# A two-group diffusion layer on one core: shared front, a last expert with areas of its own, row spread by TensorE

### Which function is being tuned?

```python
mod = silu(cond) @ w_ada + b_ada               # per group; six parts of 1024: shift1 scale1 gate1 shift2 scale2 gate2
h = x * (1 + scale1) + shift1
z = h @ w_in + b_in                            # q k v o, Fourier channels, two branch gates; 16 mLSTM gate columns
A = bidirectional mLSTM(q, k, v, i, f), per-head norm, sigmoid(o), @ w_a
B = real 2-D DFT of the Fourier channels, @ w_b
x = LN(alpha * x + gate1 * ((sigmoid(g_a) * A + sigmoid(g_b) * B) @ w_out))
h2 = x * (1 + scale2) + shift2
probs = softmax(h2 @ w_router + b_router)      # 16 experts in 4 groups: best group, then the top 2 in it
y = sum over chosen e of weight_e * ((silu(h2 @ w_gate[e]) * (h2 @ w_up[e])) @ w_down[e])
x = LN(alpha * x + gate2 * y)
```

### What was edited?

It has four parts.

1. **Front.** `FIRST_ADA` keeps only blocks 0 and 2. TensorE makes slices 0 to 3 of each; VectorE makes slices 4 to 7 as sums (`partial`), and TensorE adds these over the partitions with `pick`. The other columns come as four quarter blocks (256 columns, a new array `w_ada_ends`): the first by VectorE between the lo parts, three by TensorE. x comes from a new array `x_rows` in one load. The latent slices are turned into four banks instead of two, the context slices four at a time into bank 4; from slice 4 on VectorE makes the context columns of h (`prompts`). b_ada goes to ScalarE's queue. GpSimd's loads of m0_bc, the router weights and bias wait for the lo parts. The semaphores are merged and renumbered.
2. **Routing.** `in_row`, `in_tile`, the chosen mask and two constants are written as fp32r, so the twelve products take one pass. The table copy stands ahead of the two splits.
3. **Last expert.** Its w_down is loaded into `g_raw` when the last gate split is done, and split into an area of its own (`d_end`), with `aT_end` for the last activation. The last expert's code stands behind the loop on TensorE; with one tile, ScalarE and VectorE split w_down within the step. In that step TensorE turns the last activation instead of a further tile's rows, and the gather of that further tile is gone. The last down product goes to banks 0 and 1, signals each half, and VectorE copies and ScalarE stores them half by half.
4. **Norm rows.** Eight half rows are loaded to eight partitions; TensorE spreads each over the partitions with a column of the identity, ScalarE copies the result. The last spin is 20 instead of 36.

The diff, cut to its core:

```diff
-FIRST_ADA = (0, 2, 1, 3)
+FIRST_ADA = (0, 2)
 ...  SP
-            for s in range(2):
-                first_ada(s, slice(0, KT), ada_first_full[s])
-            sp.dma_start(mod, a["b_ada"][0, :].partition_broadcast(2)).then_inc(x_loaded, 16)
-            sp.dma_start(x_sb[:, 0:NL, :], ...); sp.dma_start(x_sb[:, NL, :], ...)
-            first_ada(2, slice(0, KT), ada_first_full[2])
-            first_ada(3, slice(0, 4), ada_first_full[3]); first_ada(3, slice(4, KT), ada_end_full)
+            for s, n in enumerate(FIRST_ADA):
+                for half in range(2):
+                    cols = slice(half * 2048, half * 2048 + 2048)
+                    sp.dma_start(...ada_first[s]...[:, cols], a["w_ada_blocks"][n][:, cols]).then_inc(ada_first_full[2 * s + half], 16)
+            sp.dma_start(x_sb.rearrange("p t d -> p (t d)"), a["x_rows"]).then_inc(x_loaded, 16)
+            for s in range(4):
+                sp.dma_start(ada_end[s]..., a["w_ada_ends"][s]).then_inc(ada_end_full[s], 16)
 ...  SP, experts
+            for r, src in ((G2L, ...), (G2C, ...), (LN2G, ...), (LN2B, ...)):       # behind load_gate_up(1)
+                sp.dma_start(rows8[2 * r:2 * r + 2, :], src.rearrange("(h n) -> h n", h=2)).then_inc(rows2_loaded, 16)
-            load_down(E - 1)
             sp.wait_ge(g_lo, 2 * E)
-            for r, src in (...): sp.dma_start(rows2[:, r, :], src.partition_broadcast(P)).then_inc(rows2_loaded, 16)
+            sp.dma_start(g_raw, a["w_down_rows"][E - 1]).then_inc(wg_full, 16)
 ...  GpSimd
+            pool.wait_ge(hT_ready, KT)       # ahead of the loads of m0_bc, wr_sb, br_bc
-            with pool.Fori(1, SLOT_TILES + 1) as j:
-                with pool.If(j < last_one + 2):
+            with pool.Fori(1, SLOT_TILES) as j:
+                with pool.If(j < last_one + 1):
 ...  ScalarE
+            act.dma_start(mod, a["b_ada"][0, :].partition_broadcast(2)).then_inc(stack_loaded, 16)
+                if k < 4: A(h_tmp[k % 2][:, TL:T], bank[4][:, k * P:(k + 1) * P], ...)
+                else: act.wait_ge(h_side, k - 3)
+                if k == 5:
+                    act.wait_ge(ada_mm, 3)
+                    for f in range(2): high(1, f, first=True)
 def step(j, e, first=False, last_of_expert=False, last_of_all=False, split=False):
+                if split: split_down(e)
+                if last_of_all: aT_high(j + 1, aT_end)
+                else: rows_high(j + 1)
 def split_down(e):
+                if isinstance(e, int) and e == E - 1:
+                    act.wait_ge(u_lo, 2 * E)
+                    split_high(d_end, g_raw, wg_full, d_hi, E)
 ...  ScalarE, end
-            aT_high(last + 1); store_y(last + 1)
+            act.wait_ge(y_stored, 16 * last + 16)
+            for n in range(2):
+                act.wait_ge(end_out, n + 1)
+                act.dma_start(y_d[bass.ds(P * last, P), n * 512:n * 512 + 512], y_end[:, n * 512:n * 512 + 512]).then_inc(y_stored, 16)
+            for j in range(8):
+                act.wait_ge(rows2_mm, j + 1)
+                A(rows2[:, j // 2, (j % 2) * 512:(j % 2) * 512 + 512], bank[4 + j % 4][:, :], ACT.Copy).then_inc(rows2_out, 1)
 ...  TensorE, front
+            for s in range(2):
+                pe.wait_ge(ada_first_full[2 * s], 16)
+                for k in range(4): MM(bank[s][0:2, :], cond_k[:, k, :], ada_first[s][:, k, :], start=(k == 0), stop=False)
+            for s in range(2):
+                pe.wait_ge(ada_dve, 8 * s + 8)
+                for c in range(2): last = MM(bank[s][0:2, :], pick[:, 2 * c:2 * c + 2], ada_acc[s][c], start=False, stop=(c == 1))
+                last.then_inc(ada_mm, 1)
+            turn_mod(range(0, 4)); turn_prompts(0); turn_latents 0 to 3
+            end_ada(1, 0, 1); end_ada(2, 7, 0); two products with pick for quarter 0; turn_prompts(1); turn_latents 4, 5
+            turn_mod(range(4, 6)); end_ada(3, 7, 1); turn_latents 6, 7; turn_mod(range(6, 8)); pe.wait_ge(mcols_ready, 3)
 ...  TensorE, routing
-                last = MM(bank[7][:, 0:ROW_TILES], in_row[:, n, :], in_tile[:, n, :], ...)
+                last = MM(bank[7][:, 0:ROW_TILES], in_row_r[:, n, :], in_tile_r[:, n, :], ...)
 ...  TensorE, step: in place of turn_rows(j + 1) when last_of_all
+                    pe.wait_ge(aT_ready, j); pe.wait_ge(a_ready, j + 1); turn_a()
 ...  TensorE, end
+            with pe.If(last < lo + 1):
+                step(lo, E - 1, E - 2, last_of_all=True)
+                down(last + 1, E - 1, end=True)
             pe.wait_ge(y_out, 2 * last)
-            down(last + 1, E - 1)
+            for j in range(8):
+                if j >= 4: pe.wait_ge(rows2_out, j - 3)
+                MM(bank[4 + j % 4][:, :], ident[0:8, j:j + 1].to_broadcast([8, P]), rows8[:, :], start=True, stop=True).then_inc(rows2_mm, 1)
-            spin(36, 7)
+            spin(20, 2)
 ...  VectorE, front (dve); partial() makes one scaled slice per k and group, summed
+            for s in range(2):
+                dve.wait_ge(ada_first_full[2 * s + 1], 16)
+                partial(ada_acc[s], ada_first[s], range(4, 8), 4)
+            partial(end_acc, ada_end[0], range(0, 4), 0); h_low(0); partial(4, 6); h_low(1); partial(6, 8); h_low(2); h_low(3)
+            mod_end(0, 0); low part of wgate; mod_cols(4, 6, 2); prompts 4, 5; h_low(4); mod_end(1, 7); h_low(5)
+            mod_cols(6, 8, 3); prompts 6, 7; low(0, 0); h_low(6); h_low(7); low(1, 1)
 ...  VectorE, routing: slot_i, two small operations, then slot_tok, then the splits
-            split_low(g_hl, g_raw, g_hi, g_lo, 0, halves=(1,)); split_low(u_hl, u_raw, u_hi, u_lo, 0, halves=(0,))
             dve.wait_ge(routing_mm, 2)
             V.tensor_copy(slot_tok[:, :], bank[7][:, 0:ROW_TILES]).then_inc(table_ready, 1)
+            split_low(g_hl, ..., halves=(1,)); split_low(u_hl, ..., halves=(0,))
 ...  VectorE, last step with one tile: product; first half of split_down; aT_low(j + 1, aT_end); second half
+            for n in range(2):
+                dve.wait_ge(down_mm, last + 1 + n)
+                V.tensor_copy(y_end[:, n * 512:n * 512 + 512], bank[n][:, :]).then_inc(end_out, 1)
+            dve.wait_ge(rows2_out, 8)
```

More of the change, by code:

```diff
@@ L911, in expert @@
                         last = first_last(act, least=1)
-                    step(last, e, last_of_expert=ahead)
+                    step(last, e, last_of_expert=ahead, last_of_all=not ahead)
                 with act.If(only < lo + 1):
-                    step(lo, e, first=first, last_of_expert=ahead)
-                    split_down(e)
+                    step(lo, e, first=first, last_of_expert=ahead, last_of_all=not ahead, split=not ahead)
+                    if ahead:
+                        split_down(e)
             act.wait_ge(x1_ready, NT)
@@ new lines, in turn_latents, with turn_prompts, turn_mod @@
+                    last = turn(bank[LATENT_BANK[k % 4]][:, tt * P:(tt + 1) * P], x_sb[:, tt, k * P:(k + 1) * P])
+                last.then_inc(x_turned, 1)
+            def turn_prompts(g):
+                if g:
+                    pe.wait_ge(h_full, 4)
+                for k in range(4):
+                    turn(bank[4][:, k * P:(k + 1) * P], x_sb[:, NL, (4 * g + k) * P:(4 * g + k + 1) * P])
+            def turn_mod(ks):
+                for k in ks:
+                    for kind in range(2):
+                        n = 8 * kind + k
+                        last = turn(bank[6][:, 2 * n:2 * n + 2], mod[:, n * P:(n + 1) * P], 2)
+                last.then_inc(cols_turned, 1)
@@ new lines, in _, with end_ada @@
+            pe.wait_ge(mod_ready, 2)
+            turn_mod(range(0, 4))
+            pe.wait_ge(x_loaded, 16)
+            turn_prompts(0)
+            for k in range(4):
+                turn_latents(k)
+            def end_ada(s, b, half):
+                pe.wait_ge(ada_end_full[s], 16)
+                for k in range(KT):
+                    last = MM(bank[b][0:2, half * 256:half * 256 + 256], cond_k[:, k, :], ada_end[s][:, k, :], start=(k == 0), stop=(k == KT - 1))
+                return last
@@ new lines, in _ @@
+            end_ada(1, 0, 1)
+            end_ada(2, 7, 0)
+            pe.wait_ge(ada_dve, 32)
+            for c in range(2):
+                last = MM(bank[0][0:2, 0:256], pick[:, 2 * c:2 * c + 2], ada_acc[0][c][:, 0:256], start=(c == 0), stop=(c == 1))
+            last.then_inc(ada_mm, 1)
+            turn_prompts(1)
+            turn_latents(4)
+            turn_latents(5)
+            pe.wait_ge(mod_ready, 3)
+            pe.wait_ge(mcols_ready, 1)
+            turn_mod(range(4, 6))
+            end_ada(3, 7, 1).then_inc(ada_mm, 1)
@@ L1308, in turn_a, with down @@
                 last.then_inc(a_turned, 1)
-            def down(n, e):
+            def down(n, e, end=False):
+                aT = aT_end if end else aT_hl
+                hl = d_end if isinstance(e, int) and e == E - 1 else d_hl
                 pe.wait_ge(aT_ready, n)
```

361 lines of the change are left out of this document (213 added, 148 removed).

### Where does the old version spend its time?

How to read it: one execution, slowest core, us unless ns; L and a number is a source line. 1 busy time by engine, 2 the same in 40 slices (tenths; PEclk the granted TensorE clock), 3 DMA queues, 4 the chain that set the end, 5 groups by cost and what they waited for, 6 DMA issues and landing times.

```text
span 1204.5 us, 15558 instructions
## 1 busy us (share of the span) xinstructions
PE 1131.2 (94%) x5915; PEld 928.3 (77%) x5916; DVE 677.0 (56%) x956; ACT 475.3 (39%) x591; POOL 133.6 (11%) x125
## 2 busy tenths in 40 slices
PE   6899999999999998999899989988999999999874
PEld 1498889999999995666766668886888888788751
DVE  0499992221222116466736239673378888888628
ACT  0531222233243323312512000214478888888614
POOL 3000000000000000000002119410010221211130
PEclk9999999999999998999999999879999999999988
DMA  8644631221112540204312141414769999999743
GB/s 338 254 175 148 229 140 49 93 71 71 70 71 70 156 140 1 70 1 112 141 70 70 70 183 79 171 40 175 279 254 391 399 403 398 404 407 397 297 160 131
DMA packets 42147, 216.12 MB, mean 179 GB/s; under 512 B 3421, under 2 KB 17993, under 8 KB 30961
## 3 DMA queue, kind: packets, MB, share of 16 engines
q1 hardware_dynamic: 34917, 190.65, 41.7%
q0 software_dynamic: 4592, 15.40, 3.7%
q10 hardware_dynamic: 2592, 9.44, 1.9%
HBM read 193.92 MB, written 21.55 MB: 179 GB/s over the span
## 4 chain that ended last, share of the span: by engine, by line
PE 72%; DVE 13%; DMA 8%; ACT 4%; issue 3%; ACTq 0%; SPq 0%; POOL 0%; POOLq 0%; DVEq 0%
PE bank L952 16%; PE bank L953 16%; PE bank L954 16%; DMA z<-w_gate_rows 6%; PE bank L1233 5%; PE bank L943 3%; PE bank L972 2%; PE bank L1102 2%; DVE z L1429 2%; DVE g_hl L1729 1%; PE bank L1120 1%; PE bank L1235 1%; ACT g_hl L838 1%; PE bank L1251 1%; PE bank L1122 1%
## 5 line engine op out<-in xcount | busy, mean ns | idle before, releaser
L952 PE MATMUL bank<-hT_hi,w_hl 128*128 128x320 f32 x832 | 258.6, 311 | 1.1 <-DVE w_hl L1385 1.1
L953 PE MATMUL bank<-hT_lo,w_hl 128*128 128x320 f32 x832 | 256.5, 308 | 0.0
L954 PE MATMUL bank<-hT_hi,w_hl 128*128 128x320 f32 x832 | 255.8, 307 | 0.0
L952 PEld LDWEIGHTS bank<-hT_hi,w_hl 128*128 128x128 f32 x832 | 156.4, 188 | 7.4 <-issue 5.2
L954 PEld LDWEIGHTS bank<-hT_hi,w_hl 128*128 128x128 f32 x832 | 156.4, 188 | 0.0
L953 PEld LDWEIGHTS bank<-hT_lo,w_hl 128*128 128x128 f32 x832 | 156.3, 188 | 0.0
L1385 DVE TENSOR_TENSOR w_hl<-r,w_hl 128x1024 fp32r<-128x1024 f32 x52 | 63.5, 1222 | 138.6 <-ACT w_hl L673 138.5
L673 ACT ACTIVATE w_hl<-r 128x1024 fp32r<-128x1024 f32 x52 | 54.8, 1055 | 80.3 <-PE bank L954 80.3
L1729 DVE TENSOR_TENSOR g_hl<-z,g_hl 128x2048 fp32r<-128x2048 f32 x32 | 72.0, 2288 | 23.2 <-ACT g_hl L838 23.2
L1729 DVE TENSOR_TENSOR d_hl<-z,d_hl 128x2048 fp32r<-128x2048 f32 x32 | 71.9, 2289 | 23.1 <-ACT d_hl L838 23.1
L708 ACT ACTIVATE z<-bank,cols 128x320 f32<-128x320 f32 (+1 forms) x52 | 27.5, 529 | 121.9 <-PE bank L954 121.8
(11 more groups left out here) (334 smaller groups left out, 2028.6 us busy)
## 6 DMA issues: line engine op xcount, KB each, us to landing
z<-w_gate_rows SPq DMA_DIRECT2D x16, 2048.0 KB, 11.4
z<-w_up_rows SPq DMA_DIRECT2D x16, 2048.0 KB, 11.1
z<-w_down_rows SPq DMA_DIRECT2D x16, 2048.0 KB, 10.9
r<-w_in_blocks SPq DMA_DIRECT2D x26, 1024.0 KB, 4.8
z<-w_ada_blocks SPq DMA_DIRECT2D x8, 2048.0 KB, 7.7
y_d<-r ACTq DMA_DIRECT2D x18, 512.0 KB, 11.3
r<-w_ada_blocks SPq DMA_DIRECT2D x3, 2048.0 KB, 14.7
y_d<-zeros SPq DMA_DIRECT2D x1, 4608.0 KB, 19.3
```

The lines of the kernel that those rows point to most:

```text
L952: MM(dst, sta(0), mov(0), start=start, stop=False)
L953: MM(dst, sta(0), mov(1), start=False, stop=False)
L954: return MM(dst, sta(1), mov(0), start=False, stop=stop)
```

### How long did it take before?

| | us |
|---|---|
| median of 3 runs | 1204.89 (1204.47 to 1208.51) |
| the profiled execution's own time | 1206.22 |
| its span, first to last instruction | 1204.5 |
| TensorE busy in it | 1131.2 (94%) |
| VectorE busy | 677.0 (56%) |
| ScalarE busy | 475.3 (39%) |
| GpSimd busy | 133.6 (11%) |

### What happened to the run time?

New time over old: 0.9849, so faster.

| | us | runs |
|---|---|---|
| before, beside it | 1204.68 (1204.25 to 1208.51) | 4 |
| after | 1186.51 (1184.98 to 1188.29) | 4 |
| after, a second measurement | 1190.92 (1187.28 to 1192.04), before 1205.34 | 5 |

The changed kernel takes 0.9849 of the time before (95% interval 0.9823 to 0.9876), and 0.9875 (0.9852 to 0.9899) when measured again: faster by 14 to 18 us. The forecast was 1180.7, in a range of 1176.5 to 1187.0. The first median lies inside that range, the second 3.9 us above it. The direction and most of the mechanism held; some 6 to 10 us did not come. The profiled run of after took 1188.29, its span 1186.6; before's span was 1204.5.

What follows compares the result with a forecast made beforehand. TensorE's back-to-back matmuls held 72% of the chain, untouched by the change. Front 9.7, routing 2.5 and tail 12.0 sum to 24.2 us: profiled 1206.22 becomes 1182.0, less 1.3 for the median, 1180.7; range 1176.5 to 1187.

Steps and rivals of the forecast that it cites:

- The front: Modulation columns before the big projection: sharing products between VectorE and TensorE and quartering blocks brings the projection 9.7 us earlier.
- first rival: Front: TensorE drops to its lower level or pieces land 3 us late; gain about 5, total 1185.4; chance 0.13.
- The routing: One-hot products before the experts: single passes instead of two, splits moved behind the table copy; 2.5 us saved.
- The tail: Last expert through final sum: earlier w_down and stores, norm-row spread and warm passes save 12.0 us.
- the wait: Last expert: TensorE waits only 0.8 us for VectorE's product; before, it waited for the w_down split until 1149.03.
- the load: Last expert's w_down load waits only for the gate split, so is issued 11.4 us earlier, landing at 1130.8.
- the split: Last w_down's split by ScalarE and VectorE ends at 1139.6, letting the last down product follow at once.
- the branch: Last expert has one tile, so the single-tile branch runs.
- The final sum's eight passes: First two columns of the final sum: warm passes take 3.5 us instead of 5.41, 1.9 gained.
- The second rival: Tail: the branch behind the loop, row spread or late w_down holds TensorE some 4 us; total 1184.7; chance 0.08.
- The slower rival: Expert loop: w_gate loads landing 3 us later for 15 experts lose 45 us, total 1226; loads' chance 0.07, slower 0.04.
- ScalarE's table load: Tail: ScalarE's new copies need a 1.28 us table load, done before TensorE wants the fifth bank.

Runs made afterwards that it cites:

- after_again: The changed kernel unaltered, measured again beside other variants on one chip; 1190.92 us, 0.9875 of before.
- r_off: The changed kernel with two-pass float32 one-hot products and VectorE's splits ahead of the table copy, as in before; 1187.48 us, 0.9869 of before.
- two_waits: The changed kernel with two waits moved: ScalarE's before the last half stores, VectorE's splits behind GpSimd's first token-column copy; 1187.14 us, 0.9858 of before.
- full_rows: The changed kernel with the norm-row spread using 128 rows, 120 of them zeros, in place of 8; 1180.59 us, 0.9810 of before.
- full_rows_again: The changed kernel with the 128-row spread alone, measured once more as a control; 1182.41 us, 0.9817 of before.
- all_fixed: The changed kernel with the 128-row spread and both waits moved (ScalarE's half store, VectorE's splits); 1181.22 us, 0.9809 of before.
- f_off: The changed kernel with the front of before, so the new routing and tail alone; 1196.61 us, 0.9938 of before.

### Why was the prediction nearly right, and where it failed?

That the first median fell inside the range is in part luck: of the nine executions of after in the two measurements seven took more than 1187.0.

*The front*, 9.7: right, in time and in steps. The second half started at 37.81 (37.2 to 38.6 forecast; the terms, 34.8 to 36.6 and 2.2, make 37.0 to 38.8), and the pair ended at 47.99 (47.0 to 48.4). TensorE's own shift, 10.1 at the gate products, had grown to 12.9 at the routing (in_row_r at 786.11, before 798.97), so 3.2 more than VectorE's 9.7 travelled. Of the eleven traces with the new front, nine have the first of the pair's two low parts at 43.9 to 44.4, and two at 45.7 and 46.4: there TensorE ran at its lower level while it reduced VectorE's share. The stretch 20 to 30 of after and of after_again:

```profile
20.00:30.00 10.00, 7.11 (x44) 3.90 (x44) 7.88 (x20) 3.92 (x7) 0.00 (x0) 1.00 0.98 412
```

```profile
20.00:30.00 10.00, 7.38 (x31) 4.78 (x32) 6.39 (x16) 1.45 (x3) 0.00 (x0) 0.66 0.99 413
```

That is the first rival's mechanism, with a price of 2 us and not 5, in two runs of eleven. From 10 to 40 us, with the pieces of the w_ada load queued, after's stretches moved 412 to 440 GB/s, so the late landing of that rival did not come.

*The routing*, 2.5: the products' 2.6 were got (2.5 forecast), though the price of 0.224 a pass in the earlier trace rows was one of the lower clock (0.50), which I had not seen, and after's products ran largely at that level too (0.62 in their stretch): at the higher one the single passes would save an estimated 1.2, half of r_off's 2.41. Then 1.1 went into GpSimd's copy beside the split that the same edit had put there. I had listed what waits behind the splits on VectorE, and not what stands beside them. The Trainium skill, "SBUF — State Buffer", section SBUF: two separate sides, says that VectorE and GpSimd share a pair of ports which one instruction holds to its end while the other is blocked; for a VectorE instruction with two operands in SBUF, as this split has, against a GpSimd one that reads SBUF. The traces agree: the copy ended within 0.1 us of the split's end, and took 0.19 in two_waits with the split held back. A further 1.6 of the shift went in expert 0's second step (816 to 831), where the clock fell to 0.61 from 818 to 822 and had been 1.00 in the same step before. Several other traces of the new kernel have a fall there too; what decides it was not tried.

*The tail*, 12.0: the wait, the load, the split and the branch came as forecast. The last down product follows after 0.9 us of waiting for VectorE's product and none for its split; from the eighteenth copy of a token column to the first y_d gather it is 52.3 us (1086.18 to 1138.48) and was 62.5 (1098.54 to 1161.06), so 10.2 of the forecast 10.5. The final sum's eight passes took 3.45, as forecast. The step that failed is the next sentence's price: **"eight products that spread the norm rows (0.88 each ...) and 20 spins ... to about 1158.0"**. The 0.88 was read from products of 128 rows at the high level. Eight-row products are no faster, and they are not neutral: they brought the clock down. The spread took 11.55 and the spins 6.99, so VectorE came at 1155.65 and not at 1148.8 (1158.0 + 3.5, less the 12.7 of shift). These 6.9 us are, within 0.1, the difference between 12.0 and the 5.2 that the tail gave in the traces (17.9 - 12.7), and full_rows gives 6.2 of them back. The second rival had named the row spread among three things and bounded it at 4.

*The slower rival* did not come: w_gate lands in 11.2 us as a median (11.4 before), and the twelve turns of the expert loop from the sixth copy of a token column to the eighteenth take 217.5 us, against 217.0 before. These turns scatter, though: 215.3 to 217.6 over the first nine traces of after and its variants.

*ScalarE's table load* took 1.28 us (at 1135.98) as in the earlier trace rows, but I had it hidden, and it was so only in part: in full_rows TensorE waits 0.37 us for the first copy behind it, 0.60 in full_rows_again, and not at all in all_fixed, where the half stores are issued earlier.

The medians lie 14 to 18 us under before, the profiled pair 17.9. Two executions of one program, on two chips, reach the tail's first gather up to 4.4 us apart (1136.81 in full_rows, 1141.17 in full_rows_again), so some of what is missing in the second measurement may lie ahead of the tail; which steps scatter so was followed only for the front and for expert 0.

### What carries over to other kernels?

When a product's price is read from another row, its count of rows belongs to the price, not because the pass gets shorter but because a run of products with few rows can cost the clock for what follows; filling the unused rows with zeros was worth 6 us here in the traces. Dummy products that bridge a wait are right only as long as TensorE would idle: placed behind work that fills the wait they are the last wait themselves, and taken out or cut too short they cost a first tile at the lower clock (5.5 us instead of 3.5). An edit that moves an instruction on VectorE should be checked against what GpSimd does at its new time, even one copy of a column.

### What did the runs show of the hardware?

- TensorE's clock fell from 1.00 to 0.50 while TensorE made 8-row products of 512 columns (six traces; in four of them without a pause, in f_off and r_off with pauses of 0.1 to 0.3 us), and stayed at 1.00 with 128-row products that are alike otherwise (five traces). Between 8 and 128 nothing was tried, nor whether the stationary rows or the moving ones decide.
- The Trainium skill, "TensorE: Matmul & The Clock Gate", section Why this matters for your kernels, says that a single product of 32 rows takes the time of one of 128. The rows here agree for 8: the shortest pass of after's spread has 587 ns, the median one of full_rows 592. What the trace adds is that the level does not stay.
- Passes of 128 x 128 against 26 float32 columns took 0.22 us at the clock 0.50 (before) and 0.12 at 1.00 (r_off).
- A GpSimd copy of one int32 a partition took 0.18 us alone (before) and 1.32 beside a VectorE subtraction of 2048 columns (after).
